# Three small experts in place of two, and gate and up of two column blocks in paired units

## The chip, the core and the metric

The kernel runs on one core of a Trainium2 chip. A core has TensorE (PE, matmuls into eight PSUM banks of 128 x 512), VectorE (DVE), ScalarE (ACT), GpSimd (POOL) and SyncE (SP, which here only starts transfers), and 16 DMA engines that move data between HBM and SBUF. The metric is the time of one execution on the device in microseconds, and lower is better. All weights are float32 in HBM.

## The reference, cut to what matters

A stack of layers on 256 tokens of width 1024: a gated delta net, a dense feed-forward, an attention with a window, a mixture of experts, and two more layers behind it. The change touches the mixture of experts alone:

```python
def moe_swiglu(x, w_router, w_gate, w_up, w_down):      # 8 experts, top 2, EXPERT_DIM = 3584
    logits = (xf @ w_router).astype(jnp.float32)
    top_val, top_idx = lax.top_k(logits, TOP_K)
    top_w = jax.nn.softmax(top_val, axis=-1)
    gates = jnp.einsum('nk,nke->ne', top_w, jax.nn.one_hot(top_idx, N_EXPERTS))
    for e in range(N_EXPERTS):
        h = jax.nn.silu(xf @ w_gate[e]) * (xf @ w_up[e])
        out = out + gates[:, e:e + 1] * (h @ w_down[e])
```

Each expert has 44 MB of weights (gate and up 1024 x 3584, down 3584 x 1024), and all eight are read: 352 MB.

## The kernel before

**Units.** The experts are put in order by their number of tokens. An expert's place in that order is its slot; slot 0 is always expert 0, so that its weights can be loaded before the router is done. A unit `(s, g)` is column block g (512 of 3584) of slot s, so there are 7 units per slot and 56 in all, and `UNITS` (lines 634 to 637) is their order, written out by hand: the big slots one behind the other, with the units of the two small slots (5 and 6) let in at given places from 10 to 46. A big slot holds up to 128 tokens, a small one up to 64. A flag (`fits`) tells whether the numbers fit; where they don't, a second pass over all weights follows.

**Loads.** SyncE loads 1 MB chunks into six raw buffers, in the order in which they are used: for unit n two chunks of gate and two of up, each 4 x 128 rows by 512 columns (2 KB in a row), then two chunks of down for unit n - 2 (8 KB in a row). A raw buffer is free when VectorE has read it.

**Halves.** Float32 precision comes from splitting each weight into an upper half (a copy of ScalarE rounded to fp32r, line 2363) and a lower half (the rest, a subtraction of VectorE, line 3256). A piece is half a chunk (128 x 1024); there are nine slots for split pieces. `after(x)` in ScalarE's and VectorE's programs stands for "the piece that takes the slot which x gave free": in this part it is the piece nine further on. ScalarE's copy waits until PE has used x and until the chunk has landed; VectorE's subtraction waits for the copy.

**PE.** A big unit takes three matmuls per product (`mm3`: upper x upper, upper x lower, lower x upper), 48 for gate and up and 24 for down. A small unit has upper and lower half of its 64 tokens beside each other in the 128 columns and takes two (`mm2`), 32 and 16; the lower partitions of the result are copied by ScalarE (`bottom`) and added by one more matmul per bank (`fold`).

**One step n of the loop** (lines 2095 to 2125 on PE, 2816 to 2961 on ScalarE, 4070 to 4105 on VectorE): PE does gate of unit n into bank 0, up into bank 1, four transposes for unit n - 1 (`turn`), the down matmuls of unit n - 2, and for a small unit the two folds of unit n behind the down pieces 1 and 3. ScalarE computes `silu` from bank 0 when gate is done (of a small unit: behind `turn`). VectorE computes `product` (line 4030), silu times bank 1, behind the split of the piece that follows up; for a small unit it stands at the end of the step, behind the four splits that follow the down pieces. PE's `claim` makes the first matmul into a bank wait for its last reader: bank 0 for the silu of the unit before, bank 1 for its product.

**Around it.** Each expert's tokens are picked, gathered (`picks`, `picked`, `gather`, rows fetched by GpSimd) in steps named by `prepare`; GpSimd adds the results into HBM (`rows_out`). Behind the last unit the loads of the next layers follow in the same queue.

Of the kernel before, what the change touches and what calls it, by code (L numbers as in the profile page):

```python
# [276 lines left out]
def _program(nc, ctx, p, out):  # L277
# [352 lines left out]
    SMALLS = (5, 6)  # L630
    BIGS = (0, 1, 2, 3, 4, 7)
    COL = {s_: i_ for i_, s_ in enumerate(BIGS + SMALLS)}
    BEGINS = [0, 1, 5, 2, 3, 6, 4, 7]
    UNITS = [(s_, g_) for s_ in BIGS for g_ in range(7)]
    for s_, places in ((5, (10, 12, 15, 17, 20, 22, 25)), (6, (31, 33, 36, 38, 41, 43, 46))):
        for g_, n_ in enumerate(places):
            UNITS.insert(n_, (s_, g_))
    PREPARE = {}
# [6 lines left out]
    prepare(5, (0, 5), (0, 6), (1, 1), (1, 2))  # L645
# [39 lines left out]
    T_moe = moe_table(W)  # L685
# [137 lines left out]
    def pool_program(gp):  # L823
# [119 lines left out]
        for n in range(NS + 1):  # L943
            for e, back_ in ((UNITS[n - 3][0], 3), (UNITS[n - 2][0], 2)):
                if n >= back_ and UNITS[n - back_][1] == 6 and e != 7 and (e in SMALLS) == (back_ == 3):
                    rows_out(e, out_before)
                    out_before = e
# [77 lines left out]
    def tensor_program(pe):  # L1025
# [946 lines left out]
        def main_experts():  # L1972
# [34 lines left out]
            def gate_up(n, q):  # L2007
                e, g = UNITS[n]
                a = TURN_OF[e]
                for i, x in enumerate(gu[n][4 * q:4 * q + 4]):  # L2010
                    _, w = piece_view(W, x)
                    if g == 0 and q == 0 and i % 2 == 0:
                        pe.wait_ge(*at("lo_g", e, i // 2))
                    pe.wait_ge(*at(lo_name(x), x))
                    if i == 0:
                        claim(q)
                    for j in range(2):
                        kk = 2 * i + j
                        if e in SMALLS:
                            k = mm2(bank[q][:, :], N4.xs[:, kk], sl(w, ALL, j), kk == 0, kk == 7)  # L2020
                        else:
                            k = mm3(bank[q][:, :], sl(N4.xg[a], ALL, kk), sl(w, ALL, j), kk == 0, kk == 7)
                    k.then_inc(*up("used", x))
                busy[q] = ("sg", n) if q == 0 else ("hh", n)
# [70 lines left out]
            for n in range(NS + 3):  # L2095
# [3 lines left out]
                if 3 <= n and UNITS[n - 3][1] == 6 and UNITS[n - 3][0] in SMALLS:  # L2099
                    fold_y(UNITS[n - 3][0])  # L2100
# [4 lines left out]
                if n == NS + 2:  # L2105
                    scatter_last(NE - 1)
# [6 lines left out]
                if 1 <= n <= NS:  # L2113
                    turn(n - 1)
# [236 lines left out]
    def scalar_program(a):  # L2351
# [492 lines left out]
        def main_experts():  # L2844
            gu, dn = T_moe

            def gather(e, hf):
                a.wait_ge(*at("gathered", e, hf))
                o, ks = v3(bank[gather_bank(MAIN, e, hf)][:, :], 4), slice(4 * hf, 4 * hf + 4)
                if e in SMALLS:  # L2850
                    if e == SMALLS[1]:
                        a.wait_ge(*at("used", gu[UNITS.index((SMALLS[0], 6))][-1]))
# [15 lines left out]
            def silu(n):  # L2868
                a.wait_ge(*(at("fold", n, 0) if UNITS[n][0] in SMALLS else at("used", gu[n][3])))
                if n > 1:  # L2870
                    a.wait_ge(*at("hh", n - 2))
                a.activation(N4.sg[:, n % 2, :], bank[0][:, :], ACT.Silu).then_inc(*up("sg", n))

            def bottom(n, q):
                a.wait_ge(*at("used", gu[n][4 * q + 3]))
# [50 lines left out]
            for n in range(NS + 1):  # L2926
# [12 lines left out]
                if n < NS and not small:  # L2939
                    silu(n)  # L2940
                if 3 <= n and UNITS[n - 3][1] == 6 and UNITS[n - 3][0] in SMALLS:
                    a.wait_ge(*at("y_fold", UNITS[n - 3][0], 1))
                    y_out(UNITS[n - 3][0], 2, 64)
# [14 lines left out]
                if small:  # L2958
                    silu(n)
                if n > 1:  # L2960
                    down(n - 2)
# [286 lines left out]
    def vector_program(v):  # L3248
# [744 lines left out]
        def main_experts():  # L3993
# [31 lines left out]
            def product(n):  # L4025
                v.wait_ge(*at("sg", n))
                v.wait_ge(*(at("fold", n, 1) if UNITS[n][0] in SMALLS else at("used", gu[n][7])))
# [566 lines left out]
```

## Time and profile before

| | us |
|---|---|
| median of three runs | 2117.64 (2116.14 to 2118.65) |
| the profiled execution | 2114.0 |
| its span, first to last instruction | 2112.2 |
| PE busy | 2052.2 (97%) |
| VectorE busy | 1737.3 (82%) |
| ScalarE busy | 1502.0 (71%) |
| mean granted clock of PE | 0.992 |

The page of the profile gives busy times of the engines, the span in 40 slices, the DMA queues and the costliest groups. Times are in microseconds from the first instruction. An engine waits where a semaphore holds it, and the views name who released it. A group is named by its line in the kernel; lines 1036 to 1038 are the three matmuls of `mm3`, 1041 and 1042 those of `mm2`, 2028 is `fold`. Matmuls overlap, so the length of one is longer than the step from one to the next.

### The profile page before, as it was taken

To read this page: it belongs to the slowest core of one execution; us is meant where nothing else is said; L and a number is where in the kernel's file an instruction comes from. 1 tells how busy PE (TensorE), PEld (TensorE's weight loads), DVE (VectorE), ACT (ScalarE), POOL (GpSimd) and SP (SyncE) were. 2 spreads that over 40 slices of the span, in tenths; PEclk is the share of its full clock that TensorE was granted. 3 is DMA by queue.
4 is the path that set the end of the run, shared out by engine and by line. 5 is a ranking of instruction groups with operands and counts; after the bars stand their busy time and mean duration, and the time that the engine had idled before them with its cause. 6 is when DMAs were issued, how large, how long until landed. Compare 5 with 4: busy or idle time off the path is not lost.

```text
span 2112.2 us, 32754 instructions
## 1 busy us (share of the span) xinstructions
PE 2052.2 (97%) x12419; PEld 1771.1 (84%) x12419; DVE 1737.3 (82%) x2218; ACT 1502.0 (71%) x2051; POOL 391.2 (19%) x358
## 2 busy tenths in 40 slices
PE   9999999989999999999999999999999999999998
PEld 8888888868878777778787778879899888999887
DVE  6757766879999999999999999886699666689775
ACT  5644444567878888788888888776578845668964
POOL 1611000001001000000000000000658600367820
PEclk9999999999999999999999999999999999999999
DMA  8225955428999999999999999985656465655561
GB/s 290 91 72 156 282 188 179 163 92 319 382 351 390 397 398 391 397 397 386 399 398 389 397 398 395 390 310 170 196 180 190 149 229 180 191 173 182 168 218 57
DMA packets 282955, 564.04 MB, mean 267 GB/s; under 512 B 19600, under 2 KB 113576, under 8 KB 268456
## 3 DMA queue, kind: packets, MB, share of 16 engines
q1 hardware_dynamic: 270992, 527.60, 69.6%
q0 software_dynamic: 11696, 34.24, 5.7%
q8 instruction: 101, 1.65, 0.3%
q14 instruction: 62, 0.51, 0.1%
q10 hardware_dynamic: 104, 0.04, 0.0%
HBM read 548.32 MB, written 13.50 MB: 266 GB/s over the span
## 4 chain that ended last, share of the span: by engine, by line
PE 72%; DVE 12%; DMA 11%; ACT 3%; issue 1%; SPq 0%; ACTq 0%; DVEq 0%
PE bank L1036 18%; PE bank L1038 18%; PE bank L1037 18%; DMA raw<-in_moe_w_gate_dram 6%; DMA raw<-in_moe_w_up_dram 5%; DVE parts L3256 4%; PE bank L1638 4%; DVE fast L3256 3%; PE bank L1639 2%; PE bank L1046 2%; PE bank L2230 1%; PE bank L1041 1%; PE bank L1042 1%; PE bank L1217 1%; ACT parts L2363 1%
## 5 line engine op out<-in xcount | busy, mean ns | idle before, releaser
L3256 DVE TENSOR_TENSOR parts<-raw,parts 128x1024 fp32r<-128x1024 f32 x701 | 845.5, 1231 | 268.8 <-ACT parts L2363 264.0
L2363 ACT CAST parts<-raw 128x1024 fp32r<-128x1024 f32 x701 | 721.6, 1046 | 388.1 <-PE bank L1038 242.7
L3256 DVE TENSOR_TENSOR fast<-raw,fast 128x1024 fp32r<-128x1024 f32 x302 | 356.1, 1216 | 18.1 <-ACT fast L2363 15.2
L2363 ACT CAST fast<-raw 128x1024 fp32r<-128x1024 f32 x302 | 309.6, 1049 | 70.9 <-PE bank L1038 24.1
L1036 PE MATMUL bank<-parts,cols 128*128 128x512 f32 x740 | 297.5, 402 | 15.9 <-DVE parts L3256 8.1
L1036 PE MATMUL bank<-cols,parts 128*128 128x256 f32 x1040 | 300.9, 289 | 0.0
L1037 PE MATMUL bank<-cols,parts 128*128 128x256 f32 x1040 | 295.2, 284 | 0.0
L1038 PE MATMUL bank<-cols,parts 128*128 128x256 f32 x1040 | 295.0, 284 | 0.0
L1038 PE MATMUL bank<-parts,cols 128*128 128x512 f32 x740 | 290.9, 393 | 0.0
L1037 PE MATMUL bank<-parts,cols 128*128 128x512 f32 x740 | 290.2, 392 | 0.0
L1036 PEld LDWEIGHTS bank<-cols,parts 128*128 128x128 f32 x1040 | 199.6, 192 | 4.0 <-issue 2.6
L1037 PEld LDWEIGHTS bank<-cols,parts 128*128 128x128 f32 x1040 | 199.7, 192 | 0.6
L1038 PEld LDWEIGHTS bank<-cols,parts 128*128 128x128 f32 x1040 | 199.8, 192 | 0.0
L1036 PEld LDWEIGHTS bank<-parts,cols 128*128 128x128 f32 x740 | 140.1, 189 | 51.7 <-issue 16.9
L1038 PEld LDWEIGHTS bank<-parts,cols 128*128 128x128 f32 x740 | 139.9, 189 | 30.3
L1037 PEld LDWEIGHTS bank<-parts,cols 128*128 128x128 f32 x740 | 140.4, 190 | 27.4
L995 POOL TENSOR_SCALAR work<-work 88x255 f32<-88x255 f32 (+2 forms) x96 | 135.0, 1414 | 4.7
L1036 PE MATMUL bank<-parts,fast 128*128 128x512 f32 x318 | 125.9, 396 | 0.0
L1038 PE MATMUL bank<-parts,fast 128*128 128x512 f32 x318 | 124.2, 390 | 0.0
L1037 PE MATMUL bank<-parts,fast 128*128 128x512 f32 x318 | 124.0, 390 | 0.0
L1036 PE MATMUL bank<-fast,cols 128*128 128x512 f32 x284 | 112.2, 395 | 7.4 <-DVE parts L3256 6.2
L1638 PE MATMUL bank<-cols,parts 128*128 128x512 f32 x336 | 118.9, 399 | 0.0
(491 smaller groups left out, 3665.6 us busy)
## 6 DMA issues: line engine op xcount, KB each, us to landing
raw<-in_moe_w_gate_dram SPq DMA_DIRECT2D x112, 1024.0 KB, 12.0
raw<-in_moe_w_up_dram SPq DMA_DIRECT2D x112, 1024.0 KB, 11.6
raw<-in_moe_w_down_dram SPq DMA_DIRECT2D x112, 1024.0 KB, 11.8
raw<-in_w_in_dram SPq DMA_DIRECT2D x76, 1024.0 KB, 5.3
raw<-in_a_w_in_dram SPq DMA_DIRECT2D x11, 1024.0 KB, 11.4
raw<-in_ffn_w_gate_dram SPq DMA_DIRECT2D x11, 1024.0 KB, 5.5
raw<-in_ffn_w_up_dram SPq DMA_DIRECT2D x11, 1024.0 KB, 5.7
raw<-in_ffn_w_down_dram SPq DMA_DIRECT2D x11, 1024.0 KB, 5.0
```

Source lines behind the costliest of these rows:

```text
L995: k = gp.tensor_scalar(L2.AA[:, h + j, 0:T - s], L2.XS[:, h + j, 0:T - s], prm[:, c:c + 1], None, ALU.mult)
L1036: pe.matmul(o, l[0], r[0], start=start, stop=False)
L1037: pe.matmul(o, l[0], r[1], start=False, stop=False)
L1038: return pe.matmul(o, l[1], r[0], start=False, stop=stop)
L1041: pe.matmul(o, both, r[0], start=start, stop=False)
L1042: return pe.matmul(o, both, r[1], start=False, stop=stop)
L1046: return pe.transpose(o, i, ident[0:n, 0:n])
L1217: k = pe.matmul(o[rs, 64 * j:64 * j + 64], l[rs, j, :], r[rs, j, :], start=True, stop=True)
L1638: pe.matmul(bank[b][:, :], w[0][:, k], XT_both[:, k, :], start=k == 0, stop=False, skip_group_check=True)
L1639: k_ = pe.matmul(bank[b][:, 0:T], w[1][:, k], XT[0][:, k], start=False, stop=k == 7, skip_group_check=True)
L2363: a.copy(dst[0], src).then_inc(*up(o + "hi", x))
L3256: v.tensor_tensor(dst[1], src, dst[0].bitcast(F32), ALU.subtract).then_inc(*up(o + "lo", x))
```

## The change

The small slots are 4, 5 and 6, and the big ones 0 to 3 and 7. The order of the units is new (small units at 11, 12, 15, 16, 18 to 20, 25, 26, 29, 30, 32 to 34, 39, 40, 43 to 47). Blocks 0 to 5 of a slot are taken in pairs: the first unit of a pair (kind "a") multiplies gate for both column blocks, into banks 0 and 1, from four chunks of 2 x 128 rows by 1024 columns (4 KB in a row); the second (kind "b") does up for both in the same way. Block 6 (kind "one") stays as it was. The silus of both blocks come behind unit a, the two products behind unit b. `turn` is done for unit n - 2 and `down` for unit n - 3, a step later than before, and the folds stand behind the down pieces 1 and 2.

```diff
-    SMALLS = (5, 6)
-    BIGS = (0, 1, 2, 3, 4, 7)
+    SMALLS = (4, 5, 6)
+    BIGS = (0, 1, 2, 3, 7)
...
-    for s_, places in ((5, (10, 12, 15, 17, 20, 22, 25)), (6, (31, 33, 36, 38, 41, 43, 46))):
+    for s_, places in ((4, (11, 12, 15, 16, 18, 19, 20)), (5, (25, 26, 29, 30, 32, 33, 34)), (6, (39, 40, 43, 44, 45, 46, 47))):
...
+    KIND = ["one" if g_ == 6 else "ab"[g_ % 2] for s_, g_ in UNITS]
...
+    def unit_pieces(n):
+        e, g = UNITS[n]
+        if KIND[n] != "one":
+            mine = []
+            for k0 in range(0, 8, 2):
+                src = chosen_rows(W, "moe_w_gate" if KIND[n] == "a" else "moe_w_up", e, lambda w, k=k0, c=1024 * (g // 2): rows_of(w, k, k + 2)[:, :, c:c + 1024])
+                mine += W.chunk((2, 1024), [(whole, src)], [one(i) for i in range(2)])
+            return mine
...
+            if n >= 3:
+                dn.append(last if n == NS + 2 else down_pieces(W, n - 3))
...
     # PE
+            def gate_up(n, part):
...
+                        if KIND[n] == "one":
+                            q, kk, wj = i // 4, 2 * (i % 4) + j, sl(w, ALL, j)
+                            first = i % 4 == 0 and j == 0
+                        else:
+                            q, kk, wj = j, i, sl(w, ALL, 0, slice(512 * j, 512 * j + 512))
+                            first = i == 0
+                        if first:
+                            claim(q)
...
+                if KIND[n] == "one":
+                    busy[part] = ("hh", n) if part else ("sg", n)
+                elif part:
+                    busy[0], busy[1] = (("sg", n), ("sg", n + 1)) if KIND[n] == "a" else (("hh", n - 1), ("hh", n))
...
-                if 1 <= n <= NS:
-                    turn(n - 1)
+                if 2 <= n <= NS + 1:
+                    turn(n - 2)
...
-                    if j in (1, 3):
-                        fold(n, j // 2)
-                if 2 <= n <= NS + 1:
-                    down(n - 2, folds if small else None)
+                    if j in (1, 2):
+                        fold(n, j - 1)
+                if 3 <= n <= NS + 2:
+                    down(n - 3, folds if small else None)
...
     # ScalarE, step n
                     if small:
+                        if KIND[n] != "one":
+                            bottom(n, 0)
                         bottom(n, 1)
                     after(gu[n][7])
...
-                if n:
-                    turn(n - 1)
+                if n > 1:
+                    turn(n - 2)
...
-                if small:
+                if small and KIND[n] == "one":
                     silu(n)
-                if n > 1:
-                    down(n - 2)
+                if n < NS and KIND[n] == "a":
+                    silu(n)
+                    silu(n + 1)
+                if n > 2:
+                    down(n - 3)
...
     # VectorE
+            def products_of(n):
+                if KIND[n] == "b":
+                    product(n - 1)
+                if KIND[n] != "a":
+                    product(n)
...
-                    for x in gu[n][4:6]:
+                    for x in gu[n][4:7]:
                         after(x)
-                    if n == 0:
-                        product(n)
-                    after(gu[n][6])
-                    if n and e not in SMALLS:
-                        product(n)
+                    if e not in SMALLS:
+                        products_of(n)
                     after(gu[n][7])
...
-                if n > 1:
-                    down(n - 2)
+                if n > 2:
+                    down(n - 3)
                 if e in SMALLS:
-                    product(n)
+                    products_of(n)
```

What is left out: the same shift by one step in the loops' ends and in GpSimd's stores, `prepare` for slot 4, and the waits that name a unit's last piece.

## Rows read from the trace of the kernel before

**Rows 1.** The page, part 2: busy tenths of 40 slices, PE and DMA.

```profile
PE   9999999989999999999999999999999999999998
...
DMA  8225955428999999999999999985656465655561
GB/s 290 91 72 156 282 188 179 163 92 319 382 351 390 397 398 391 397 397 386 399 398 389 397 398 395 390 310 170 196 180 190 149 229 180 191 173 182 168 218 57
```

**Rows 2.** Windows between products: length, busy us (instructions), granted clock, DMA share, GB/s.

```profile
498.40:647.30 148.90, 143.05 (x648) 118.31 (x648) 144.67 (x195) 117.20 (x134) 10.31 (x4) 0.98 0.99 370
647.30:1265.60 618.30, 593.36 (x2656) 486.35 (x2655) 580.56 (x565) 518.79 (x587) 15.46 (x10) 0.99 1.04 395
1265.60:1398.60 133.00, 133.00 (x604) 110.64 (x604) 123.05 (x118) 108.14 (x121) 3.78 (x3) 1.00 1.04 395
```

**Rows 3.** DMA view of the middle: packets, MB, share of 16 engines.

```profile
DMA packets 92564, 244.01 MB, mean 395 GB/s; under 512 B 3805, under 2 KB 3805, under 8 KB 82913
...
q1 hardware_dynamic: 91004, 238.01, 100.5%
```

**Rows 4.** Groups by line, VectorE, middle: count, busy us, mean ns, idle before, releaser.

```profile
L3256 DVE TENSOR_TENSOR parts<-raw,parts 128x1024 fp32r<-128x1024 f32 x254 | 300.6, 1220 | 25.2 <-ACT parts L2363 22.8
L3256 DVE TENSOR_TENSOR fast<-raw,fast 128x1024 fp32r<-128x1024 f32 x203 | 240.5, 1220 | 12.1 <-ACT fast L2363 9.6
L4030 DVE TENSOR_TENSOR work<-work,bank 128x512 f32<-128x512 f32 x38 | 25.8, 680 | 0.0
L4039 DVE TENSOR_TENSOR fast<-bank,fast 128x512 fp32r<-128x512 f32 x25 | 17.1, 683 | 0.0
L4037 DVE TENSOR_TENSOR fast<-bank,fast 128x256 fp32r<-128x256 f32 x13 | 5.4, 417 | 0.0
```

**Rows 5.** DMA view, 6 us with 2 KB rows: GB/s of slices, packets.

```profile
GB/s 423 396 355 382 396 423 369 355 382 437 396 328 396 410 423 314 410 382 423 355 369 382 532 355 341 369 369 410 382 341 396 382 369 464 369 396 355 437 492 328
DMA packets 1153, 2.34 MB, mean 390 GB/s; under 512 B 42, under 2 KB 42, under 8 KB 1144
```

**Rows 6.** DMA view, 3 us with 8 KB rows (down).

```profile
DMA packets 172, 1.28 MB, mean 426 GB/s; under 512 B 16, under 2 KB 16, under 8 KB 16
```

**Rows 7.** DMA view, three loads of 4 KB rows (feed-forward's down).

```profile
GB/s 0 0 0 145 0 251 414 453 414 405 376 10 0 0 0 0 106 77 135 405 424 434 424 357 145 0 0 0 0 10 145 87 386 424 424 414 424 154 0 0
DMA packets 817, 3.16 MB, mean 186 GB/s; under 512 B 48, under 2 KB 48, under 8 KB 816
```

**Rows 8.** Timeline of one hand-over, unit 41 (small) to 42: start us, length us.

```profile
1168.12 0.49 PE L2028 MATMUL bank<-fast 128*128 128x512 f32 x1 [1.17 <-ACT fast L2876]
...
1170.45 0.47 PE L1036 MATMUL bank<-parts,cols 128*128 128x512 f32 x1 [1.83 <-DVE parts L3256]
...
1171.27 4.63 DVE L3256 TENSOR_TENSOR fast<-raw,fast 128x1024 fp32r<-128x1024 f32 x4 [0.22 <-ACT fast L2363]
...
1175.82 0.68 DVE L4030 TENSOR_TENSOR work<-work,bank 128x512 f32<-128x512 f32 x1
```

**Rows 9.** Groups by line, ScalarE, middle.

```profile
L2363 ACT CAST parts<-raw 128x1024 fp32r<-128x1024 f32 x255 | 260.7, 1051 | 58.3 <-DMA raw<-in_moe_w_up_dram 18.2 <-DMA raw<-in_moe_w_gate_dram 16.0 <-DMA raw<-in_moe_w_down_dram 11.5
...
L2872 ACT ACTIVATE work<-bank 128x512 f32<-128x512 f32 x38 | 22.6, 595 | 0.0
L2876 ACT CAST fast<-bank 64x512 fp32r<-64x512 f32 x28 | 16.3, 583 | 0.7
```

**Rows 10.** Windows behind two waits of PE (clock: third number from the end).

```profile
1170.97:1174.38 3.41, 3.41 (x9) 2.65 (x8) 3.19 (x4) 3.19 (x5) 0.00 (x0) 0.50 1.02 407
590.70:597.53 6.83, 5.33 (x15) 4.39 (x16) 6.83 (x8) 1.40 (x3) 0.00 (x0) 0.50 1.00 372
```

**Rows 11.** Timelines of two waits of PE for VectorE.

```profile
512.37 0.47 PE L1036 MATMUL bank<-parts,cols 128*128 128x512 f32 x1 [1.41 <-DVE work L4030]
...
592.20 0.98 PE L2003 MATMUL bank<-work 128*128 128x2 f32 x4 [3.79 <-DVE cols L4023]
```

More of the change, by code:

```diff
@@ L684, in moe_table, with main_table @@
         return gu, dn
-    T_moe = moe_table(W)
+    def unit_pieces(n):
[6 more added lines that the diff above has]
+            return mine
+        mine = []
+        for name in ("moe_w_gate", "moe_w_up"):
+            for kh in range(2):
+                src = chosen_rows(W, name, e, lambda w, k=4 * kh, c=512 * g: rows_of(w, k, k + 4)[:, :, c:c + 512])
+                mine += W.chunk((4, 512), [(whole, src)], [two(i) for i in range(2)])
+        return mine
+    def main_table():
+        gu, dn = [], []
+        for n in range(NS + 3):
+            if n < NS:
+                gu.append(unit_pieces(n))
+                W.used(*gu[-1])
+            if n == NS + 1:
+                last = down_pieces(W, NS - 1)
+            if n >= 3:
+                dn.append(last if n == NS + 2 else down_pieces(W, n - 3))
+                W.used(*dn[-1])
+        return gu, dn
+    T_moe = main_table()
     W.bar()
@@ L2094, in main_experts @@
             gather_first(1)
-            for n in range(NS + 3):
+            for n in range(NS + 4):
                 small = n < NS and UNITS[n][0] in SMALLS
@@ L2868, in silu @@
             def silu(n):
-                a.wait_ge(*(at("fold", n, 0) if UNITS[n][0] in SMALLS else at("used", gu[n][3])))
+                if KIND[n] == "one":
+                    b = 0
+                    a.wait_ge(*(at("fold", n, 0) if UNITS[n][0] in SMALLS else at("used", gu[n][3])))
+                else:
+                    b = "ab".index(KIND[n])
+                    a.wait_ge(*(at("fold", n - b, b) if UNITS[n][0] in SMALLS else at("used", gu[n - b][7])))
                 if n > 1:
                     a.wait_ge(*at("hh", n - 2))
-                a.activation(N4.sg[:, n % 2, :], bank[0][:, :], ACT.Silu).then_inc(*up("sg", n))
+                a.activation(N4.sg[:, n % 2, :], bank[b][:, :], ACT.Silu).then_inc(*up("sg", n))
             def bottom(n, q):
-                a.wait_ge(*at("used", gu[n][4 * q + 3]))
+                a.wait_ge(*at("used", gu[n][4 * q + 3 if KIND[n] == "one" else 7]))
                 a.copy(N4.fold_in[q][64:128, :], bank[q][64:128, :]).then_inc(*up("bottom", n, q))
@@ L2925, in main_experts @@
             fits = None
-            for n in range(NS + 1):
+            for n in range(NS + 2):
                 small = n < NS and UNITS[n][0] in SMALLS
@@ L2938, in main_experts @@
                     picked(0)
-                if n < NS and not small:
+                if n < NS and not small and KIND[n] == "one":
                     silu(n)
-                if 3 <= n and UNITS[n - 3][1] == 6 and UNITS[n - 3][0] in SMALLS:
-                    a.wait_ge(*at("y_fold", UNITS[n - 3][0], 1))
-                    y_out(UNITS[n - 3][0], 2, 64)
+                if 4 <= n < NS and UNITS[n - 4][1] == 6 and UNITS[n - 4][0] in SMALLS:
+                    a.wait_ge(*at("y_fold", UNITS[n - 4][0], 1))
+                    y_out(UNITS[n - 4][0], 2, 64)
                 for e, hf in prepared(n, "gather"):
@@ L4026, in product @@
                 v.wait_ge(*at("sg", n))
-                v.wait_ge(*(at("fold", n, 1) if UNITS[n][0] in SMALLS else at("used", gu[n][7])))
+                m, b = (n + 1, 0) if KIND[n] == "a" else (n, 1)
+                v.wait_ge(*(at("fold", m, b) if UNITS[n][0] in SMALLS else at("used", gu[m][7])))
                 if n > 1:
                     v.wait_ge(*at("h_turned", n - 2))
-                v.tensor_tensor(N4.hh[:, n % 2, :], N4.sg[:, n % 2, :], bank[1][:, :], ALU.mult).then_inc(*up("hh", n))
+                v.tensor_tensor(N4.hh[:, n % 2, :], N4.sg[:, n % 2, :], bank[b][:, :], ALU.mult).then_inc(*up("hh", n))
+            def products_of(n):
[3 more added lines that the diff above has]
+                    product(n)
             def turn(n):
@@ L4069, in main_experts @@
             fits = None
-            for n in range(NS + 1):
+            for n in range(NS + 2):
                 e, g = UNITS[n] if n < NS else (NE, 0)
```

43 lines of the change are left out of this document (21 added, 22 removed).

## The prediction

> **What bounds the kernel now.** I read the page's 40 slices first, for where the experts lie and which engine has no room there [rows 1]. From slice 9 to 26 the DMA engines are at nine tenths and move about 395 GB/s, and PE is at nine tenths too; nowhere else do both hold. The diff touches this part alone. It has 56 units (one expert, one block of 512 of its columns: 2 MB each of gate, up and down); the last write of each is one `product`, and the products of units 0, 9, 47 and 55 cut the part into three stretches [rows 2]. **First** (9 units): 148.9 us, VectorE busy 144.7. **Middle** (38 units, all 14 small ones among them): 618.3 us, 16.27 a unit. **Last** (8 units, big): 133.0 us with PE busy for all of it, so a big unit costs PE 133.0/8 = 16.6 us, and one of its 604 matmuls 0.22.
>
> The change can pay in the middle alone, so I asked each resource what it would need there. DMA: 244.0 MB in the stretch, its main queue at 100.5% of 16 engines [rows 3]; it has no room. PE: 24 x 16.6, and 14 small units at 16.6 - 22 x 0.22 = 11.8, is 564 of 618. ScalarE is busy for 518.8. VectorE: busy 580.6 [rows 2], or 15.28 a unit; most is the lower half of each weight piece (L3256, 12 a unit, 1.22 us each [rows 4]), which no unit size changes. Its waits there, 22.8 + 9.6 us, are for ScalarE's upper half [rows 4], which waits for DMA. So the DMA engines set the middle, and VectorE comes 6% behind them. That near second decides my forecast.
>
> **The rows of 4 KB.** Of seven blocks per expert six are loaded with rows of 1024 columns. The trace of before has all three sizes: a stretch with 2 KB rows alone moves 390 GB/s [rows 5], one with the 8 KB rows of down 426 [rows 6], and full slices of a 4 KB load elsewhere show mostly 405 to 424 [rows 7]. A chunk of 1.05 MB costs 2.69 us at 390; at 417, which I take, 2.51; the bounds are 0 and 0.23 us saved (390 and 426). Four of them are 0.72 us a paired unit. The new middle is units 11 to 47, 37 units (21 small, 16 big, 5 of them single): before, 37 x 16.27 = 602 us; its DMA floor falls by 32 x 0.72 = 23 us to 579.
>
> The Trainium skill speaks against this gain: DMA: Bandwidth & Descriptors (Specifications) puts line rate at transfers of 512 B and more, which 2 KB rows already pass. The slices above do not agree, as 390 stands against 426.
>
> **The third small expert.** Seven units fall from 16.6 to 11.8 us of PE, 34 us. PE does not set the middle and the run of big units at either end stays 19 units long in all (11 and 8 for 10 and 9), so by itself this is worth 0; it is cover for what follows. Without that cover PE would need 34 us more of the same stretch.
>
> **The pairs: a hand-off that was not there.** Before, the gate half of a unit uses bank 0 and the up half bank 1. A small unit's `product`, which frees bank 1, stands on VectorE behind the four lower halves that follow its down matmuls. That cost little, since the next unit could run its whole gate half first. Now a pair's two gates fill both banks, then its two ups. After the second unit of a small pair both products stand behind those four lower halves, and the next unit claims bank 0 with its first matmul. How long that is, one hand-over shows: next unit's first matmul at 1170.45, four lower halves, product at 1175.82 [rows 8]. With both banks claimed PE would wait those 5.4 us; the floor, with nothing queued, is one upper half, one lower half and one product, 1.05 + 1.22 + 0.68 = 3.0 [rows 4, 9]. It occurs 11 times (after units 12, 16, 19, 20, 26, 30, 33, 34, 40, 44, 46; unit 48 claims bank 1 late).
>
> Two prices hang on it. **Clock:** the wait for a fold and the one of the hand-over above, 1.17 and 1.83 us, were followed by 3.41 us at a granted 0.50, and a wait of 3.79 us lies in 6.83 us at 0.50, the 1.2 GHz level [rows 8, 10, 11]. Half of that is lost, 1.7 us (up to 3.4). **VectorE runs dry:** the lower half ahead of the product fills the last of the nine free slots, so VectorE has nothing until PE has used a piece and ScalarE has made the next upper half: four to six matmuls at twice 0.22 and 1.05, some 2.8 to 3.7 us. That falls on the engine that is second.
>
> So I follow the chain from hand-off to hand-off, with the step of VectorE at (4.63 - 1.22)/3 = 1.14 us in a queue [rows 8], a turn of 0.68 or, small, 0.42, and products of 0.68 [rows 4]. Two small units cost VectorE 24 x 1.14 + 2 x 0.42 + 2 x 0.68 = 29.6. Big units behind a hand-off go at PE's pace, as all slots are full.
> - Two big, two small (units 13 to 16, 27 to 30, 41 to 44): 16.6 + 1.7, then 16.6 - 1.8 (its down is of a small unit, 8 matmuls fewer), 2.3 for the upper and lower half behind them, 2.0 for products and turn, 29.6: together 67.0 against 4 x 16.27 = 65.1. Three times +1.9.
> - One big, two small (17, 31): 18.3 + 2.3 + 1.4 + 29.6 = 51.6 against 48.8, twice +2.8.
> - A small unit behind a hand-off (20, 34, 47): 2.8 + 12 x 1.14 + 0.42 + 0.68 = 17.6 against 16.27, three times +1.3.
> - Four big, two small (21, 35): 4 x 16.6 + 1.7 - 5.4 + 2.3 + 2.0 + 29.6 = 96.6 against 97.6, twice -1.0.
> - The rest (11, 12, 45, 46): 0.
>
> The sum is 5.7 + 5.6 + 3.9 - 2.0 = +13 us. In every one of these the DMA floor (62 us for four units) lies below, so the faster rows are not collected.
>
> **The later order.** Turns and downs come a unit later. At the end this moves one down behind the last gate and up, in a stretch that PE sets: 0. At the start units 1 to 3 have no down between them: unit 1 waits for the silu behind the whole of unit 0, unit 2 for two products where it waited 1.41 us for one [rows 11]. I bound this by 0 (VectorE sets that stretch, and PE may wait) and 8 (three waits of an upper half and two copies on ScalarE, 2.2 each [rows 9], and one fall of the clock), and take 4. The folds of a small unit (j = 1 and 2) wait for two copies of 0.58 in a row and two silus of 0.60 [rows 9] instead of one; VectorE is some pieces behind by then and covers it: 0, at worst 9 x 1.2 = 11, a risk to the upper side. The gathers and picks move with the units, SyncE still loads in the order of use, and GpSimd's stores come one unit later: 0. Where two stores fall together (unit 51), the wait for the first stands on ScalarE behind the silus that PE needs: 0, at worst an upper half, 1.05, later.
>
> Sum: +13 + 4 = +17. The profiled run took 2114.0 us (span 2112.2 and 1.8 around it), which becomes 2131; the median of three is 3.6 above it, so on that scale **2135**.
>
> **Rivals.**
> **1. The rows pay (faster).** If the hand-offs fall into time in which VectorE waits for DMA anyway, the middle ends at its DMA floor: -23 + 4, so 2099, and 2095 without the start's price. For it: VectorE idles 618.3 - 580.6 = 38 us in the middle now. Against: 579 would ask it to be busy 37 x 15.28 = 565, 98%, and to lose under 14 us in 11 drains of 2.8 or more. Chance 0.27. It decides from the point at which a hand-off drains VectorE for less than some 1.3 us.
> **2. Balance.** Drains of about 2 us without a clock loss: 565 + 22 = 587 on VectorE, and the rest of the 15 us given back in folds and at the start: 2118. Chance 0.18.
> **3. The rows are no faster.** The DMA engines keep the rate of before at 4 KB too: the DMA floor stays 602, the two runs of four big and two small end there and not 1.0 earlier, so 2137. The plateaus of 4 KB were short, so chance 0.1. The rule of the Trainium skill quoted above would have it so.
> **4. The small slots do not fit.** The flag needs at most 64 tokens in each of the three last; a second pass over all weights would cost 352 MB at 395 GB/s, some 890 us. The reference's inputs route 59, 43 and 32 there: under 0.01.
>
> **How the numbers follow.** Forecast 0.45, slower. With rival 3 slower has 0.55, rival 2 gives 0.18 within 0.2% (4 us, about what a measurement of this kernel can tell from no change), rival 1 gives 0.27. Forecast and rivals on both sides must be in the range: below, 2095; above, the clock at 3.4 lost on 7 hand-overs to a big unit (+12), and VectorE at its measured 15.28 a unit rather than the 14.8 that I count (37 x 0.4, +15): 2162, say 2160. The likeliest case alone goes from 2124 (start at 0, and no clock lost on four of the seven) to 2160.
>
> **What would show it.** In the new trace: 2.51 us per chunk of 4 KB rows, 412 GB/s or more where DMA is full, but a mean rate in units 11 to 47 that is not above 395; some 11 waits of PE in L1036 or L1041 for `product` of 4 us or more, each followed by a granted 0.50; VectorE without work for 2 us or more behind each; SyncE waiting for buffers longer. If the mean rate is 408 or more and PE waits for products are under 2 us, rival 1 is right and my order of VectorE's queue is what was wrong.

## The result, and the profile of the changed kernel

The changed kernel takes 2148.81 us (median; 2143.56 to 2156.16) against 2117.15 us before, a ratio of 1.0151 with an interval of 1.0118 to 1.0184: slower by 31.7 us. Its profiled execution took 2156.2 us (span 2154.4), which is the slowest of its four, at a mean granted clock of 0.977 where it was 0.992. In the new file the lower half is L3306, the upper half L2403, `product` L4081, `mm3` L1066 to 1068, `mm2` L1071 and 1072, `fold` L2068.

The page, part 2, of the changed kernel (compare [rows 1]):

```profile
PE   9999999998999987988898979999999999999988
...
DMA  8225865429999999999999999994656465655551
GB/s 284 99 81 155 274 195 166 157 94 351 334 362 401 361 379 367 391 393 370 383 364 407 356 371 396 399 336 151 194 177 200 149 222 184 183 184 175 172 187 63
```

The share of busy DMA engines still reads nine tenths in slices 9 to 26, but the rate beside it now goes up and down between 334 and 407, where it stood near 395 before; and PE shows sevens and eights where it had nines. Share and rate have come apart: nine tenths stand beside 334 GB/s as well as beside 407.

Next the windows, cut at the products of units 10, 48 and 55, so that the middle holds 38 units and 21 small ones, as it held 38 and 14 in [rows 2]. Columns as there: length, PE, its weight loads, VectorE, ScalarE, GpSimd (instructions), granted clock, DMA share, GB/s.

```profile
512.40:666.50 154.10, 148.57 (x670) 123.14 (x671) 143.60 (x183) 120.72 (x136) 4.85 (x4) 0.98 0.93 348
666.50:1313.60 647.10, 578.13 (x2520) 473.06 (x2519) 577.88 (x566) 523.89 (x605) 16.04 (x10) 0.94 0.99 378
1313.60:1424.90 111.30, 111.30 (x505) 92.60 (x504) 106.74 (x103) 93.18 (x103) 4.42 (x3) 1.00 1.02 405
```

The middle went from 618.3 to 647.1 us, +28.8. PE has 136 matmuls fewer there, 30 us at 0.22 each, but its busy time fell by 15 alone (593.4 to 578.1), as the clock fell from 0.99 to 0.94. The rate fell from 395 to 378 GB/s. Outside the middle little changed: unit 10 ends at 666.5, where 647.3 and one more big unit of 16.6 gave 663.9 (+2.6); the last seven units take 111.3, where seven eighths of 133.0 gave 116.4 (-5.1); and the next layer begins 31.7 us behind the last product instead of 24.9 (+6.8). The last two belong together: one `down` of 5.4 us has moved behind the last gate and up, and three small ones into the last stretch. Together 28.8 + 2.6 - 5.1 + 6.8 = +33.1 us in the experts. The other 9 us of this execution lie in the last layer, on GpSimd's chain, in code that the diff doesn't touch, and differ from execution to execution; the medians have 31.7.

The DMA view of the middle (compare [rows 3]):

```profile
GB/s 417 413 379 359 342 388 402 326 403 409 372 314 380 386 399 417 412 375 369 349 401 362 356 399 396 357 322 387 409 394 414 412 331 349 366 416 378 337 380 361
DMA packets 59865, 244.87 MB, mean 378 GB/s; under 512 B 3820, under 2 KB 3820, under 8 KB 50028
...
q1 hardware_dynamic: 58511, 239.66, 96.6%
...
raw<-in_moe_w_gate_dram SPq DMA_DIRECT2D x76, 1024.0 KB, 8.0
```

The same view of the kernel before (the last number of the second line is the median time in us from the issue of a load to its landing):

```profile
GB/s 368 396 396 398 398 398 398 398 398 399 372 398 398 397 398 402 398 397 396 396 384 377 393 398 400 398 398 397 398 397 398 398 372 398 396 397 397 397 396 398
...
raw<-in_moe_w_gate_dram SPq DMA_DIRECT2D x76, 1024.0 KB, 12.1
```

The best slices reach 412 to 417, where no slice before stands above 402; others fall to 314. The faster rows are there, and they are not collected. A load of gate lands 8.0 us after its issue, for 12.1 before, a sign that fewer loads stand ahead of it in the queue: SyncE can issue one only when VectorE has freed a buffer. The waits of the middle say who is late (waiter, released by whom: total us, times, longest):

```profile
PE bank L1066 <- DVE work L4081: 33.4, 7, 6.0
PE bank L1071 <- DVE work L4081: 27.0, 4, 6.9
PE bank L2068 <- ACT fast L2921: 8.6, 7, 2.1
...
DVE parts L3306 <- ACT parts L2403: 34.7, 33, 3.6
DVE fast L3306 <- ACT fast L2403: 26.7, 22, 3.6
```

PE waits 7 + 4 = 11 times for a product, 60.4 us or 5.5 each. VectorE's waits for an upper half have doubled, from 22.8 + 9.6 in [rows 4] to 61.4; the longest is 3.6. SyncE's waits for a buffer went from 479.2 us (260.6 + 218.6) to 520.7 (291.6 + 229.1), but they are 78% and 80% of the stretch, so these alone do not tell the two kernels apart. One hand-over, of the small unit 26 to the big unit 27, in the timeline (start us, length us, and in brackets the idle time ahead and its releaser):

```profile
941.11 1.23 DVE L3306 TENSOR_TENSOR parts<-raw,parts 128x1024 fp32r<-128x1024 f32 x1
...
942.24 1.29 DVE L4081 TENSOR_TENSOR work<-work,bank 128x512 f32<-128x512 f32 x2
...
943.08 0.77 PE L1066 MATMUL bank<-fast,cols 128*128 128x512 f32 x1 [5.33 <-DVE work L4081]
...
946.01 1.04 ACT L2403 CAST fast<-raw 128x1024 fp32r<-128x1024 f32 x1 [5.74 <-PE bank L1068]
...
947.09 1.23 DVE L3306 TENSOR_TENSOR fast<-raw,fast 128x1024 fp32r<-128x1024 f32 x1 [3.56 <-ACT fast L2403]
```

The two products stand behind the last of the four lower halves (941.11), PE has waited 5.33 us when the first frees bank 0, ScalarE can begin the next upper half only when PE has used a piece, 2.9 us later, and VectorE is dry for 3.56. VectorE's idle time behind the eleven hand-overs is 3.56 five times, 2.71 four times, 2.14 and 2.15: 32.9 us in all.

Two of the stretches with a low clock, the second behind unit 46 (windows, columns as above):

```profile
941.33:948.16 6.83, 5.08 (x12) 4.06 (x13) 3.27 (x4) 1.04 (x1) 0.00 (x0) 0.50 1.03 410
1282.66:1289.49 6.83, 3.31 (x8) 2.67 (x9) 4.12 (x6) 1.04 (x1) 0.00 (x0) 0.50 1.05 392
```

The clock falls to 0.50, the 1.2 GHz level, while PE still waits, and stays there for 5.08 and 3.31 us after it has begun again. The middle has nine stretches of 6.83 us and three of 3.41, one of which follows a wait of 2.10 us for a fold and the others the eleven hand-overs; the part of these in which PE works sums up to 46.8 us, half of which, 23.4, is lost by this estimate: 2.1 each.

The Trainium skill has a pattern near this one: TensorE: Matmul & The Clock Gate (A second HAM failure mode: psum-queue depth-cycling) tells of a kernel in which PE idles briefly and often between groups of matmuls as it cycles through PSUM banks, and pays for the fallen clock again and again. The trace agrees as to the banks and the repeated fall: the eleven waits are for banks 0 and 1, and at each the clock falls to 0.50. But the waits here are not brief, 3.3 to 6.9 us.

### The profile page after: what moved, and what is told of

Same layout as the page of the kernel before. It is cut to its first block, busy times and chain, and to the rows that moved or that the text cites. A ratio compares the mean times of both kernels' runs of the same rounds, so it can differ in the third digit from the quotient of the medians.

```text
span 2154.4 us, 32442 instructions
## 1 busy us (share of the span) xinstructions
PE 2038.6 (95%) x12267; PEld 1757.6 (82%) x12267; DVE 1739.0 (81%) x2218; ACT 1508.4 (70%) x2067; POOL 391.6 (18%) x358
## 3 DMA queue, kind: packets, MB, share of 16 engines
q1 hardware_dynamic: 221840, 527.60, 68.2%
## 4 chain that ended last, share of the span: by engine, by line
PE 69%; DVE 16%; POOL 6%; issue 3%; ACT 3%; DMA 2%; SPq 1%; DVEq 0%; ACTq 0%; POOLq 0%
PE bank L1066 17%; PE bank L1068 17%; PE bank L1067 17%; DVE parts L3306 7%; DVE fast L3306 5%; PE bank L1668 4%; POOL work L1025 3%; PE bank L1071 3%; PE bank L1072 3%; PE bank L1669 2%; PE bank L1076 2%; POOL work L1029 2%; PE bank L1247 1%; DMA work<-in_w_ig_dram 1%; POOL work L1020 1%
## 5 line engine op out<-in xcount | busy, mean ns | idle before, releaser
L3306 DVE TENSOR_TENSOR parts<-raw,parts 128x1024 fp32r<-128x1024 f32 x701 | 846.1, 1233 | 289.2 <-ACT parts L2403 279.8
L2403 ACT CAST parts<-raw 128x1024 fp32r<-128x1024 f32 x701 | 720.3, 1046 | 392.9 <-PE bank L1068 294.3
L3306 DVE TENSOR_TENSOR fast<-raw,fast 128x1024 fp32r<-128x1024 f32 x302 | 355.3, 1219 | 38.6 <-ACT fast L2403 33.7
L2403 ACT CAST fast<-raw 128x1024 fp32r<-128x1024 f32 x302 | 307.1, 1049 | 89.6 <-PE bank L1068 68.7
L1066 PE MATMUL bank<-cols,parts 128*128 128x256 f32 x1040 | 300.4, 289 | 0.0
L1066 PE MATMUL bank<-parts,cols 128*128 128x512 f32 x652 | 264.6, 406 | 17.7 <-DVE work L4081 15.0
L1068 PE MATMUL bank<-parts,cols 128*128 128x512 f32 x652 | 257.7, 395 | 0.0
L1067 PE MATMUL bank<-parts,cols 128*128 128x512 f32 x652 | 257.7, 395 | 0.0
L1066 PEld LDWEIGHTS bank<-cols,parts 128*128 128x128 f32 x1040 | 199.2, 192 | 4.0 <-issue 2.0
L1066 PEld LDWEIGHTS bank<-parts,cols 128*128 128x128 f32 x652 | 125.2, 192 | 47.8 <-DVE parts L3306 13.7
L1068 PEld LDWEIGHTS bank<-parts,cols 128*128 128x128 f32 x652 | 124.5, 191 | 27.2
L1067 PEld LDWEIGHTS bank<-parts,cols 128*128 128x128 f32 x652 | 125.2, 192 | 24.6
L1066 PE MATMUL bank<-fast,cols 128*128 128x512 f32 x260 | 106.0, 408 | 26.2 <-DVE work L4081 20.1
L1071 PE MATMUL bank<-parts,fast 128*128 128x512 f32 x280 | 113.1, 404 | 13.6 <-DVE work L4081 13.6
L1066 PE MATMUL bank<-parts,fast 128*128 128x512 f32 x314 | 125.1, 399 | 0.0
L1068 PE MATMUL bank<-parts,fast 128*128 128x512 f32 x314 | 122.9, 391 | 0.0
L1067 PE MATMUL bank<-parts,fast 128*128 128x512 f32 x314 | 122.7, 391 | 0.0
```

The source lines that it names most:

```text
L1066: pe.matmul(o, l[0], r[0], start=start, stop=False)
L1067: pe.matmul(o, l[0], r[1], start=False, stop=False)
L1068: return pe.matmul(o, l[1], r[0], start=False, stop=stop)
L1071: pe.matmul(o, both, r[0], start=start, stop=False)
L2403: a.copy(dst[0], src).then_inc(*up(o + "hi", x))
L3306: v.tensor_tensor(dst[1], src, dst[0].bitcast(F32), ALU.subtract).then_inc(*up(o + "lo", x))
```

## The experiments

The theory: both products of a small pair stand in VectorE's queue behind four lower halves that do not need them, and this hand-off, with its fall of the clock and its dry VectorE, eats what the longer rows and the third small slot bring. The rivals: the place in the queue does not matter and pairs are slow for another reason; the rows bring nothing; the third small slot does harm.

**Products first.** In VectorE's program the two products go ahead of the four lower halves of `down`; nothing else is changed.

```diff
-                if n > 2:
-                    down(n - 3)
                 if e in SMALLS:
                     products_of(n)
+                if n > 2:
+                    down(n - 3)
```

> The changed kernel, with the two products of a small pair (and the one of a single small unit) ahead of the four lower halves that follow the down matmuls, instead of behind them. Theory 1 (the hand-off costs the time): the 11 waits of PE for a product, 60 us in the changed kernel, fall under 1.5 us each, the half clock behind them (72 us of the middle at 0.50) nearly goes, VectorE no longer runs dry; units 11 to 48 take 590 to 605 us instead of 647, the kernel 2100 to 2115. Theory 2 (the pairs themselves, their late silus and folds and the later turn and down, cost it): the waits move to folds and silus and the kernel stays above 2135. Theory 3 (the rows of 4 KB come slower): above 2135 too.

It takes 2099.97 us (2098.48 to 2106.63), ratio 0.9933 [0.9913 to 0.9953]: 48.8 us below the changed kernel, and 17 below the kernel before. The window of its middle:

```profile
666.50:1263.50 597.00, 566.10 (x2522) 461.07 (x2521) 572.35 (x566) 521.38 (x604) 16.92 (x10) 0.98 1.02 408
```

PE's waits in that window:

```profile
PE bank L2068 <- ACT fast L2921: 20.6, 11, 3.3
PE bank L1066 <- DVE work L4081: 6.3, 6, 1.7
...
PE bank L1071 <- DVE work L4081: 1.2, 2, 0.6
```

VectorE's waits for an upper half:

```profile
DVE parts L3306 <- ACT parts L2403: 16.4, 19, 2.6
DVE fast L3306 <- ACT fast L2403: 5.0, 7, 2.0
```

And the DMA view of it:

```profile
DMA packets 59667, 243.53 MB, mean 408 GB/s; under 512 B 3792, under 2 KB 3792, under 8 KB 49987
...
q1 hardware_dynamic: 58315, 238.32, 99.5%
```

The same 38 units take 597.0 instead of 647.1 us. PE waits 7.5 us for products instead of 60.4 (the longest 1.7, a little over the 1.5 expected). VectorE waits 21.4 us for an upper half instead of 61.4, and behind none of the eleven hand-overs for as much as 0.3. The main DMA queue is full again, at 408 GB/s. So, with the long rows in place, the order of VectorE's queue is the cause of the whole loss and more, and the DMA engines set the middle once it is mended. PE waits for folds longer than in the changed kernel (20.6 for 8.6), and the four falls of the clock that are left in the middle stand at such waits, of 2.4 to 3.3 us (20.5 us at 0.50 in all, where the changed kernel has 71.7). What they cost while DMA is last was not tested.

**Products in the middle.** As above, but behind two of the four lower halves, which stands between the two orders.

```diff
-                for x in dn[n]:
+                for j, x in enumerate(dn[n]):
                     after(x)
+                    if j == 1 and isinstance(between, int):
+                        products_of(between)
...
-                    down(n - 3)
-                if e in SMALLS:
-                    products_of(n)
+                    down(n - 3, n if e in SMALLS else None)
```

> The changed kernel, with the products of small units behind two of the four lower halves. Theory 1: each hand-off is shorter by two steps of VectorE, 2.3 us, so waits of 5.5 become about 3.2, with a shorter fall of the clock: half of the loss is back, 2115 to 2132. Theories 2 and 3: as the changed kernel, 2144 to 2156.

2124.88 us (2114.36 to 2128.75), ratio 1.0036 [1.0020 to 1.0052]. With no, two and four lower halves ahead of the products the kernel takes 2100, 2125 and 2149 us: some 12 us for each lower half put in front, over eleven hand-offs.

**The same place in the kernel before.** There `product` of a small unit was put ahead of the four lower halves in the same way.

```diff
-                if n > 1:
-                    down(n - 2)
                 if e in SMALLS:
                     product(n)
+                if n > 1:
+                    down(n - 2)
```

> The kernel before, with the product of a small unit ahead of the four lower halves that follow the down matmuls. Theory 1: there bank 1 is claimed half a unit later, so its place was worth next to nothing: 2112 to 2121. Rival (the place of the product costs the same there): 2085 to 2105.

2117.44 us, ratio 1.000 [0.999 to 1.001]. The place cost nothing before, which fits a next unit that has a whole gate half to do in bank 0 first. The change did not bring the order in; it made an order that was there cost something.

**The clock by itself.** In the changed kernel, sixteen matmuls whose result nobody reads were added behind the `down` of each small unit that ends a pair or stands alone (all but unit 47), 176 in all. VectorE's queue is as it was.

```diff
+                if small and KIND[n] != "a" and n != 47:
+                    claim(6)
+                    for i in range(16):
+                        pe.matmul(bank[6][:, :], N4.fold_m, N4.fold_in[0], start=i == 0, stop=i == 15)
```

> The changed kernel with sixteen added matmuls behind the down projection of each small unit that is followed by a big one. Nobody reads their result; they only keep the matmul engine at work for about 3.6 us of the time in which it waits for the first product of the next unit. This separates the two prices of the hand-over. If the fall of the granted clock behind the waits is a part of the loss (nine stretches of 6.83 us at 0.50 in the middle of the changed kernel, about 3.4 us of work lost in each), most of these stretches go and the kernel takes 2124 to 2140 us. If only VectorE's running dry behind the wait counts, the clock stays up and the time does not move: 2143 to 2156. If the added matmuls themselves delay the down projection or its fold, it is slower than 2156.

2128.21 us (2124.29 to 2132.76), ratio 1.0050 [1.0032 to 1.0068]: 20.6 us below the changed kernel, with 176 matmuls more. The window of its middle:

```profile
669.00:1297.20 628.20, 598.77 (x2696) 489.50 (x2695) 577.62 (x567) 523.90 (x605) 16.05 (x10) 1.00 1.01 390
```

PE's waits there, now for a product (L4085 in this file) in the last two rows alone:

```profile
PE bank L2169 <- DVE fast L4100: 8.2, 7, 1.7
PE bank L2068 <- ACT fast L2925: 7.5, 7, 1.6
PE bank L1066 <- DVE work L4085: 7.1, 5, 2.0
PE bank L1071 <- DVE work L4085: 5.1, 4, 1.3
```

PE still waits for the product at nine of the eleven hand-overs, so there the added matmuls had ended before it came. The granted clock is 1.00, one stretch of 3.41 us at 0.50 is left, and the middle is 18.9 us shorter (647.1 to 628.2). (The expectation's 3.4 us per stretch took PE to be at work in all of it; behind a hand-over it works in 3.3 to 5.1 of the 6.83.) So of the 50.1 us between the changed kernel's middle and the 597.0 with products first, the fallen clock is 18.9, and 31.2 are left for the hand-off itself, the wait of PE and the dry VectorE behind it, which no run here divides further.

**Rows of 2 KB in the changed kernel.** Each chunk of a pair comes in two transfers of 512 columns.

```diff
-                src = chosen_rows(..., lambda w, k=k0, c=1024 * (g // 2): rows_of(w, k, k + 2)[:, :, c:c + 1024])
-                mine += W.chunk((2, 1024), [(whole, src)], [one(i) for i in range(2)])
+                loads = []
+                for h in range(2):
+                    src = chosen_rows(..., lambda w, k=k0, c=1024 * (g // 2) + 512 * h: rows_of(w, k, k + 2)[:, :, c:c + 512])
+                    loads.append((lambda d, h=h: d[:, :, 512 * h:512 * h + 512], src))
+                mine += W.chunk((2, 1024), loads, [one(i) for i in range(2)])
```

> The changed kernel, with each chunk of 1024 columns loaded by two transfers of 512 columns (2 KB in a row) into the same places. Theory 1: in the changed kernel the DMA engines wait for buffers, so their rate counts for nothing: within 0.4% of the changed kernel, 2140 to 2156. Theory 3 (rows of 4 KB slower): below 2135. If the rows carry a gain that the hand-off hides only partly: 2158 to 2172.

2147.31 us, ratio 1.0166 [1.0139 to 1.0192]: the changed kernel's time within its spread, with a middle of 646.3 us for 647.1. There the long rows are worth nothing.

**Rows of 2 KB with the products first.** Both edits together.

> The kernel with products first, with each chunk of 1024 columns loaded as two transfers of 512 columns (2 KB in a row). Theory 1: with the hand-off gone the DMA engines set the middle, and there the row counts: rate of the middle from 408 back to about 395 GB/s, units 11 to 48 from 597 to about 616 us, the kernel 2114 to 2124. Rival (rows do not matter, the products' place gave all of the gain): 2096 to 2106.

2129.21 us (2119.79 to 2134.18), ratio 1.0071 [1.0054 to 1.0088]: 29 us more than products first with long rows, and more than I had expected. The middle is that of the kernel before (616.5 us for 618.3): without long rows, pairs bring nothing there. The profile is of the fastest of the six executions, at 2119.8 us; where the others lose the rest is not shown. Two things differ from the kernel with the products first, though: the size of the rows, and two transfers per chunk.

**Two transfers, rows of 4 KB, products first.** This takes the two apart: each chunk is cut by its two blocks of 128 rows instead of by columns.

```diff
-                    src = chosen_rows(..., lambda w, k=k0, c=1024 * (g // 2) + 512 * h: rows_of(w, k, k + 2)[:, :, c:c + 512])
-                    loads.append((lambda d, h=h: d[:, :, 512 * h:512 * h + 512], src))
+                    src = chosen_rows(..., lambda w, k=k0 + h, c=1024 * (g // 2): rows_of(w, k, k + 1)[:, :, c:c + 1024])
+                    loads.append((lambda d, h=h: d[:, h:h + 1, :], src))
```

> The kernel with the products first, and each chunk of gate and up of a pair loaded in two transfers of 512 KB that keep rows of 4 KB. The same kernel with rows of 2 KB had two transfers per chunk as well and took 2129 us where one transfer with rows of 4 KB took 2100, so two things were changed there at once. If the size of the row makes the rate, this kernel stays at 2098 to 2107 and the stretch of the middle moves 408 GB/s or near it. If the number of transfers does (192 more issues on SyncE, and a copy of ScalarE that waits for two landings), it takes 2115 to 2130 and moves some 396 GB/s.

2105.31 us (2100.23 to 2113.08), ratio 0.9934 [0.9917 to 0.9950], where one transfer per chunk had 0.9933. The window of its middle:

```profile
670.50:1267.70 597.20, 563.58 (x2522) 460.17 (x2521) 572.36 (x567) 521.60 (x604) 16.66 (x10) 0.99 1.03 408
```

The window of the middle of the kernel with 2 KB rows:

```profile
664.50:1281.00 616.50, 572.19 (x2523) 463.46 (x2522) 574.94 (x567) 522.47 (x603) 15.32 (x10) 0.98 1.04 396
```

The number of transfers costs nothing that shows (597.2 for 597.0 us in the middle; the medians differ by 5.3, but the two spreads overlap), and the size of the rows is worth 24 us by the medians (2129.2 to 2105.3) and 19.3 in the middle of the profiled executions. The rate of 396 and 408 GB/s, with the DMA engines full in both, says the same. By the rule of the Trainium skill that line rate begins at 512 B (DMA: Bandwidth & Descriptors, Specifications) these two would be equal; the measurement decides, and here it is against the rule.

**The third small slot.** Once alone, in the kernel before (small slots 4, 5 and 6, unpaired, rows of 2 KB; the places of the units spread as there), and once taken away from the kernel with the products first:

```diff
-    SMALLS = (4, 5, 6)
-    BIGS = (0, 1, 2, 3, 7)
+    SMALLS = (5, 6)
+    BIGS = (0, 1, 2, 3, 4, 7)
```

The small units stand at new places in both; with two small slots and the products first they are 11, 12, 15, 16, 18 to 20, 32, 33, 36, 37 and 39 to 41.

> The kernel before, with a third small expert alone (units 4, 5, 6 small, every second place from 10 on), unpaired, rows of 2 KB. Theory 1: the middle is set by DMA, PE's 34 us are worth nothing: 2113 to 2121. Rival (PE sets the middle): 2085 to 2100.

> The kernel with products first, with two small experts (slots 5 and 6) in place of three, still in pairs and with rows of 4 KB. If DMA sets the middle with room for PE: within 0.3%, 2094 to 2106. If the third small expert is the cover that the faster rows need (PE at 16.6 us a big unit against some 15.3 of DMA): seven units more at PE's pace, 2103 to 2125. My number: 2110.

Alone: 2115.70 us, ratio 1.0001 [0.9988 to 1.0014], no difference. With the products first and two small slots: 2113.64 us, ratio 0.9981 [0.9969 to 0.9992], 13.7 us more than with three. Its middle takes 603.4 us with PE busy for 583.7 of it, against 597.0 and 566.1, and the last seven units 117.8 against 114.3. The third slot is worth nothing while 2 KB rows set the pace and 14 us once they don't. That it is cover, as PE comes next, fits PE's share of 97%; the places of the small units differ as well and were not varied by themselves.

**The start.** The products first, and slot 0 taken in single units, so that its first units wait for no pair.

```diff
-    KIND = ["one" if g_ == 6 else "ab"[g_ % 2] for s_, g_ in UNITS]
+    KIND = ["one" if g_ == 6 or s_ == 0 else "ab"[g_ % 2] for s_, g_ in UNITS]
```

> The kernel with products first, with the seven units of slot 0 taken singly as before (kind one, rows of 2 KB), all others in pairs. Theory: the waits of PE for silus and products of the first pairs (4.5, 1.7, 1.8 and 1.4 us, with one fall of the clock) are what the start lost: 4 to 9 us less than products first, 2091 to 2096. Rival (VectorE sets the start, the waits cost nothing): 2098 to 2102.

2096.44 us (2093.96 to 2108.70), ratio 0.9917 [0.9885 to 0.9950], the lowest median of all these kernels. Unit 10 ends at 662.2 instead of 666.5. PE's waits from 490 to 666 us in the changed kernel:

```profile
PE bank L1066 <- ACT work L2917: 7.4, 3, 4.3
PE bank L2033 <- DVE cols L4073: 2.2, 1, 2.2
PE bank L1066 <- DVE work L4081: 1.7, 1, 1.7
```

And in this one:

```profile
PE bank L2033 <- DVE cols L4073: 3.8, 1, 3.8
PE bank L1066 <- DVE work L4081: 2.3, 3, 0.9
PE bank L1066 <- DVE parts L3306: 0.5, 1, 0.5
```

Three waits for a silu go, and unit 10 is 4.3 us earlier. The size of the gain stays open. By the medians it is 3.5 us, just short of the range expected and within the spread of both kernels. Counted from the first load of a gate chunk (396.3 and 398.9) it is 6.9 us, 270.2 to 263.3. Part of that may be slot 0's rows, which this edit takes back to 2 KB: in the kernel with 2 KB rows and the products first, which keeps the pairs, the same distance is 266.9 (397.6 to 664.5).

## Why the prediction was right, and where it was off

The forecast was 2135 us, slower; it is 2148.8, slower, within the range. Direction and mechanism held; the sum for the middle was too small, +13 for +28.8. That the time lies in the range says little, as 2095 to 2160 held the rivals on both sides too. The upper bound has a slip: 15.28 less 14.8 is 0.48 a unit, 18 us over 37 units and not 15. Point by point:

- **What bounds the kernel before: DMA, with VectorE behind it.** Held. Neither the place of the product (1.000) nor a third small slot (1.0001) moved the kernel before, and with the products first the size of the rows alone takes the middle from 616.5 us, near the 618.3 of before, to 597.2. That VectorE is the next was not tested by itself.
- **Rows of 4 KB: 0.18 us a chunk, -23 us on the floor of the middle, not collected.** Held. The floor that the forecast has for 37 units, 579, is 595 with a 38th of 16.27; with the products first the middle took 597.0. The 23 measured 19.3 there. In the changed kernel the same rows brought nothing (647.1 with them, 646.3 without).
- **The third small slot: 0 by itself, cover otherwise.** Held: 1.0001 alone, and 14 us where DMA had become faster.
- **The hand-off: 11 times, PE waits 5.4 us, VectorE runs dry for 2.8 to 3.7.** Held in the main: 11 waits, 5.5 us on average, three of them below the 4 us that were to show it (3.26 twice, 3.75); dry for 3.56 five times, and six times for less than forecast, 2.1 to 2.7.
- **The clock: 1.7 us lost, at seven hand-overs to a big unit, and four matmuls at half speed at those to a small one.** Too small. This came to 7 x 1.7 + 3 x 0.9 = 14.6 us; with the added matmuls, 18.9 came back. The clock fell at all eleven, also at the one behind unit 44, whose next two units the forecast put among "the rest" at 0.
- **The chain from hand-off to hand-off.** The step that failed is the sum of its lengths. They follow from the starts of the products in the timelines; the first column is the forecast's, and the columns behind it are the changed kernel, that with the added matmuls, and that with the products first:

  | stretch (from product to product) | forecast | changed | clock kept | products first |
  |---|---|---|---|---|
  | two big, two small (12-16, 26-30, 40-44) | 67.0 | 67.8, 68.2, 68.2 | 65.8, 67.5, 65.8 | 61.3, 61.3, 61.4 |
  | one big, two small (16-19, 30-33) | 51.6 | 52.4, 52.6 | 50.2, 50.2 | 46.2, 46.9 |
  | one small (19-20, 33-34, 46-47) | 17.6 | 19.0, 19.1, 18.5 | 17.4, 17.4, 17.0 | 14.8, 14.6, 14.8 |
  | four big, two small (20-26, 34-40) | 96.6 | 98.9, 99.2 | 98.4, 97.6 | 99.8, 97.8 |
  | two small (44-46) | 32.5 | 35.9 | 33.6 | 30.7 |

  Each is 1 to 10% over its forecast, 17.1 us over the eleven stretches. Units 11 and 12 took 38.1 for the forecast's 32.5, +5.6, and unit 48 took 9.1 for 16.3, -7.1: most of both is the place of the small products, four steps of 1.14 later in the queue, which comes in at unit 12 and goes out at unit 48 (with the products first, 33.6 and 14.1). Together that is 15.6 of the 15.8 that the middle missed by. Some 4 of it is the clock (18.9 for 14.6). Of the rest the largest piece is the runs of four big units, 2.3 and 2.6 over: they take 97.6 us or more with the clock kept and with the products first as well, and "-1.0 each" was wrong in sign. The windows of the changed kernel from the product of the last big unit to that of the last small one (24 to 26, 38 to 40, and 14 to 16, behind two big units alone):

  ```profile
  905.34:942.84 37.50, 31.84 (x143) 25.84 (x141) 36.44 (x39) 31.91 (x36) 2.36 (x2) 0.98 1.02 407
  1144.21:1181.90 37.69, 31.92 (x144) 26.00 (x142) 36.45 (x38) 31.70 (x36) 1.72 (x1) 0.98 1.02 405
  736.84:772.48 35.64, 28.42 (x128) 23.01 (x126) 35.64 (x36) 31.39 (x36) 0.00 (x0) 0.97 1.01 384
  ```

  VectorE is busy for 36.4 us in the first two and for all of the third; the forecast too has it last there. But in the first two the DMA engines also move 405 to 407 GB/s, near their best, and with the products first VectorE is busy there for 32.1 and 32.2 of 37.0 and 34.4 us, with waits of PE for a fold of up to 3.3. So the same length has not the same cause in both kernels, and what the forecast missed in these runs stays open.
- **Start +4, end 0.** The sum held: +2.6 at unit 10, -5.1 and +6.8 at the end, 4.3 in all. The parts are larger and cancel, as one `down` moved from the first part into the last.
- **Folds: 0.** PE waits 8.6 us for them in the changed kernel, once with 3.41 us at 0.50 behind it, and 20.6 with the products first, the faster one. That they cost the changed kernel something was not taken apart.
- **The rivals.** Rival 1, "the rows pay", needed hand-offs that drain VectorE for less than some 1.3 us and put that case at 2099: with the products first VectorE waits less than 0.3 us behind each, and the kernel takes 2100.0. It was a true account of another order of VectorE's queue. Rival 2, drains of about 2 us and no loss by the clock, at 2118, did not occur: the drains were longer and the clock fell; with the clock kept the kernel still took 2128.2. Rival 3, rows no faster, is refuted by 396 against 408 GB/s. Rival 4, a second pass of some 890 us, did not come.

## What to carry to other kernels

When a change makes one engine claim two buffers where it claimed one, look on the engine that frees them for what stands ahead of the freeing instruction: an order that cost nothing while there was a second buffer (1.000 here) can cost more than the change brings (50 us of a 597 us stretch), and moving one line then turns the loss into the gain. A hand-off has a price on each side, the wait itself and what the two engines need to get going again, so count both, and add up the time from hand-off to hand-off by the engine that is last. A shorter transfer pays only where the queue is full: look at the rate by slices, not at the DMA engines' busy share, which read 0.99 at 378 GB/s.

## What was not expected of the hardware

- 176 matmuls that do nothing made the kernel 20.6 us faster, as they kept the granted clock at 1.00 in stretches where waits of 3.3 to 6.9 us had taken it to 0.50.
- A fall of the clock came behind shorter waits too: with the products first, a wait of 2.68 us for a fold at 803.7 was followed by 6.83 us at 0.50, and the two shortest waits in the changed kernel, 3.26 us, by 3.41 only.
- With the queue full, the rate depends on the row: 396 GB/s over a stretch with 2 KB rows in gate and up, 408 with 4 KB in six blocks of seven, and the number of transfers (one of 1 MB or two of 512 KB) made no difference in the middle (597.0 and 597.2 us).
